# mLSTM state: decay and sum in one VectorE operation per head, with the decay repeated as the scale of ScalarE's copy

### What does this kernel compute?

```python
def step(carry, inp):
    C, n, m = carry
    ...
    s_qk = jnp.einsum('bhtk,bhsk->bhts', qb, kb) * jnp.exp(d - m_t[..., None])
    num = (jnp.einsum('bhts,bhsv->bhtv', s_qk, vb)
           + inter[..., None] * jnp.einsum('bhvk,bhtk->bhtv', C, qb))
    ...
    wa = jnp.exp(a - m_new[..., None])
    decay = jnp.exp(b_end + m - m_new)
    C_new = decay[..., None, None] * C + jnp.einsum('bhs,bhsv,bhsk->bhvk', wa, vb, kb)
    n_new = decay[..., None] * n + jnp.einsum('bhs,bhsk->bhk', wa, kb)
    return (C_new, n_new, m_new), h
```

### What does the change do?

VectorE no longer adds and multiplies `Cn` as two operations of 516 columns. For each head one operation multiplies the old `Cn` by the decay of the chunk and adds the update, read from PSUM; `Cn` is thus kept without the next chunk's decay. ScalarE's cast of `Cn` is split into four, one for each head, each of which applies the next chunk's decay as its scale. The semaphore between the old sum and multiply (`l_ct`) is gone, and what waited for it waits for the sum (`l_cadd`).

```diff
--- before.py
+++ after.py
@@ -131,7 +131,7 @@
     m_gate, m_gtok = sem("m_gate"), sem("m_gtok")
     g_v, g_a, g_p = sem("g_v"), sem("g_a"), sem("g_p")
     l_s, l_mask, l_ab, l_up = sem("l_s"), sem("l_mask"), sem("l_ab"), sem("l_up")
-    l_cadd, l_ct, l_cnb, l_wc = sem("l_cadd"), sem("l_ct"), sem("l_cnb"), sem("l_wc")
+    l_cadd, l_cnb, l_wc = sem("l_cadd"), sem("l_cnb"), sem("l_wc")
     l_hs, l_st, l_ag, l_den, l_rstd, l_nmr = (sem("l_" + n) for n in ("hs", "st", "ag", "den", "rstd", "nmr"))
     l_ln, l_xs, l_y = sem("l_ln"), sem("l_xs"), sem("l_y")
     l_yt, l_bk, l_sc = sem("l_yt"), sem("l_bk"), sem("l_sc")
@@ -679,10 +679,14 @@
             act.activation(out=TH_, in_=Fp, func=AF.Exp, bias=col(4)).then_inc(g_a, 1)
 
             def carry(c):
-                act.wait_ge(l_ct, c)
+
+                act.wait_ge(l_cadd, c)
                 if c >= 2:
                     act.wait_ge(l_ab, c - 1)
-                act.copy(out=Cnbb[c % 2][:], in_=Cn[:]).then_inc(l_cnb, 1)
+                for h in range(4):
+                    m = act.activation(out=Cnbb[c % 2][:, h, :], in_=Cn[:, h, :], func=AF.Copy,
+                                       scale=Ebc[:, 4 * c + h:4 * c + h + 1])
+                m.then_inc(l_cnb, 1)
 
             def norm(c):
                 act.wait_ge(l_nmr, c + 1)
@@ -830,15 +834,12 @@
 
                 dve.wait_ge(l_up, c + 1)
                 if c >= 1:
-                    dve.wait_ge(l_ct, c)
+                    dve.wait_ge(l_cadd, c)
                     dve.wait_ge(l_cnb, c)
-                upv = UPv
-                dve.tensor_tensor(out=Cn[:], in0=Cn[:], in1=upv, op=ALU.add).then_inc(l_cadd, 1)
-                if c + 1 < NT:
-                    dve.wait_ge(l_cadd, c + 1)
-                    dve.tensor_tensor(out=Cn[:], in0=Cn[:],
-                                      in1=Ebc[:, 4 * c + 4:4 * c + 8].unsqueeze(2).to_broadcast([128, 4, 129]),
-                                      op=ALU.mult).then_inc(l_ct, 1)
+                for h in range(4):
+                    m = dve.scalar_tensor_tensor(out=Cn[:, h, :], in0=Cn[:, h, :], scalar=Ebc[:, 4 * c + h:4 * c + h + 1],
+                                                 in1=UPv[:, h, :], op0=ALU.mult, op1=ALU.add)
+                m.then_inc(l_cadd, 1)
 
             def outputs(c):
                 abv = ABv
```

### Where does the old version spend its time?

How to read it: one execution, slowest core, us unless ns; L and a number is a source line. 1 busy time by engine, 2 the same in 40 slices (tenths; PEclk the granted TensorE clock), 3 DMA queues, 4 the chain that set the end, 5 groups by cost and what they waited for, 6 DMA issues and landing times. The chain is left out here.

```text
span 1540.8 us, 34592 instructions; the slowest of 8 cores (1526.9 to 1540.8 us)
## 1 busy us (share of the span) xinstructions
PE 1364.1 (89%) x11336; PEld 775.6 (50%) x11336; DVE 849.8 (55%) x2188; ACT 948.0 (62%) x1554; POOL 332.3 (22%) x464
## 2 busy tenths in 40 slices
PE   3777699978599999899998999989997899999997
PEld 2444355544355565555655556555564344444453
DVE  2988389999644432553335532355323555666664
ACT  4776477755436777677775767757687444444442
POOL 6652088877600001000010000010001100000000
PEclk9988699998699999999999999999999899999999
DMA  9971000033000003000030000030003713334423
GB/s 201 230 155 39 1 1 2 2 28 29 1 1 2 1 2 29 2 1 2 2 29 1 2 2 1 1 29 2 1 2 29 123 42 112 106 126 137 137 83 110
DMA packets 72572, 69.66 MB, mean 45 GB/s; under 512 B 30288, under 2 KB 64208, under 8 KB 72400
## 3 DMA queue, kind: packets, MB, share of 16 engines
q1 hardware_dynamic: 39120, 52.34, 10.9%
q0 software_dynamic: 33280, 15.10, 9.1%
HBM read 65.75 MB, written 16.78 MB: 54 GB/s over the span
## 5 line engine op out<-in xcount | busy, mean ns | idle before, releaser
L1104 ACT ACTIVATE pt<-psw 128x1024 bf16<-128x1024 f32 (+1 forms) x576 | 510.2, 966 | 180.9 <-PE psw L1042 176.8
L1059 PE MATMUL psw<-V,pt 128*128 128x129 bf16 x4224 | 343.9, 222 | 12.0 <-DVE osb L1157 6.4
L1059 PEld LDWEIGHTS psw<-V,pt 128*128 128x128 bf16 x4224 | 242.4, 98 | 136.7 <-issue 131.6
L1042 PE MATMUL psw<-qd,shared 64*128 64x512 bf16 (+3 forms) x1152 | 215.0, 367 | 6.5 <-ACT pt L1104 3.1
L1020 PE MATMUL psw<-hT,shared 128*128 128x512 bf16 x768 | 185.0, 386 | 10.2 <-POOL V L991 6.5
L994 POOL TENSOR_TENSOR dsm<-dsm,dmhalf 128x4 f32<-128x4 f32 x32 | 32.3, 1010 | 728.4 <-DVE dsm L1184 728.4
L367 PE MATMUL psw<-hT,wm_bf 128*128 128x512 bf16 x512 | 137.5, 417 | 7.4 <-ACT zs L629 3.6
L1345 PE MATMUL psw<-hT,shared 128*128 128x512 bf16 x512 | 123.5, 386 | 2.2 <-PEq L935 1.3
L1020 PEld LDWEIGHTS psw<-hT,shared 128*128 128x128 bf16 x768 | 71.8, 99 | 85.0 <-issue 18.0
L1042 PEld LDWEIGHTS psw<-qd,shared 64*128 64x128 bf16 x1152 | 59.7, 92 | 98.5 <-issue 51.8
L1214 DVE TENSOR_TENSOR pt<-pt,mask_bf 128x256 bf16<-128x256 bf16 x128 | 36.8, 289 | 103.1 <-ACT pt L1104 101.9
(11 more groups left out here) (202 smaller groups left out, 2134.7 us busy)
## 6 DMA issues: line engine op xcount, KB each, us to landing
hT<-x SPq DMA_DIRECT2D x32, 512.0 KB, 5.8
out<-hT SPq DMA_DIRECT2D x32, 512.0 KB, 3.3
shared<-w_in POOLq DMA_DIRECT2D x24, 256.0 KB, 7.4
kT<-x SPq DMA_DIRECT2D x9, 512.0 KB, 6.7
zs<-x SPq DMA_DIRECT2D x8, 512.0 KB, 6.5
scr<-x SPq DMA_DIRECT2D x8, 512.0 KB, 6.2
vc<-x SPq DMA_DIRECT2D x7, 512.0 KB, 5.0
shared<-w_kv POOLq DMA_DIRECT2D x8, 256.0 KB, 9.0
```

Of the source, the lines that this page charges most:

```text
L1042: x = pe.matmul(pair(s)[:, m, f:512], lhsT=keys(h, kb * 128, 128)[r, :], rhs=qdb[(8 * h + g) % NQ][r, f:512], start=True, stop=True, skip_ ...
L1059: x = pe.matmul(ps[4 + a // 3][:, (a % 3) * 129:(a % 3 + 1) * 129], lhsT=ptb[s % NP][:, m, t * 128:(t + 1) * 128], rhs=V1b[h % 2][:, kb, : ...
L1104: act.activation(out=ptb[s % NP][:, :, f:512], in_=pair(s)[:, :, f:512], func=AF.Exp).then_inc(d_exp, 1)
```

### How long did it take before?

| | |
|---|---|
| time, median of 3 runs | 1545.32 us (1540.52 to 1600.23) |
| profiled execution: its own time, its span | 1542.33 us, 1540.8 us |
| spans of the 8 cores | 1526.9 to 1540.8 us |
| whole span: PE, DVE, ACT, POOL busy | 89%, 55%, 62%, 22% |
| loop, 240 to 300 us: PE, DVE, ACT, POOL busy | 54.74, 56.15, 47.39, 52.76 of 60 us |
| loop, 300 to 350 us: PE, DVE, ACT, POOL busy | 37.94, 48.12, 28.04, 38.11 of 50 us |
| granted TensorE clock, 240 to 300, 300 to 350, 350 to 390 us | 1.00, 0.93, 0.87 |
| start of L407 in two ordinary chunks | 295.91 and 302.08 us |
| start of L839 in two chunks beside a weight transfer | 317.95 and 326.90 us |

### What happened to the run time?

Change in run time: -1.3%.

The changed kernel takes 1523.32 us (median of 4 runs) against 1542.92 us for the kernel before (median of 4): a ratio of 0.9872, 95% interval 0.9853 to 0.9891, so 19.6 us or 1.3% less. (In some runs of every kernel a part of the cores holds a lower clock over the whole span: the medians count all runs, the ratio above leaves out the one such run of each kernel, and the undisturbed ones took 1519.98 to 1524.09 us after and 1539.62 to 1545.32 us before.)

A forecast was written before the change was run, and what follows sets the result against it. Ordinary chunks (6.17 us) were held by TensorE's transposes, VectorE's gating and the next score products, so the gain lay in eight chunks beside weight transfers: 1545 less 14 gives 1531 us, range 1524 to 1542.

The forecast's parts named there:

- Where the gain lies: mLSTM loop: gain in the eight chunks beside GpSimd's weight transfers, about 14 us; almost nothing in an ordinary chunk.
- a ring that does not hold the state: Ordinary chunk, 6.17 us: transposes, VectorE's gating of 1.13 us, TensorE's 0.55 us wait, next score products; state update outside.
- What would wait instead: Chunks beside weight transfers: the tiny all-SBUF operation L865 waits for GpSimd's list, giving a chunk of about 7.1 us.
- the size of that chunk: Chunk beside a weight transfer: about 7.1 us after the change, where one took 8.95 us before.
- 8 x 1.7 us: Eight chunks beside GpSimd's weight transfers: 1.7 us saved in each, about 14 us in all.
- the waits of ScalarE and TensorE: Chunks beside transfers: ScalarE waited 22.0 us and TensorE 11.5 us for the decay multiply (L839).
- The clock: Chunks beside the weight transfers: some of the about 14 us gain is better clock, with no separate size.
- The rival, ScalarE as the new ring: Nearly full ScalarE sets the period: 0.5 us more in 28 chunks costs 14 us; no chance of its own given.
- the 1.65 us borrowed from the normalisation's four operations: ScalarE's cast of 0.62 us becomes four activations taking 1.65 us, raising ScalarE from 4.9 to about 5.9 us of 6.17.

### Why was the prediction right in kind and too small?

**The cause of the gain.** The old decay multiply, with both tensors in SBUF, was held up by GpSimd beside the eight weight transfers, for up to 4.63 us where its shortest run is 0.70 us, and what VectorE had to do behind it waited too: the value scaling and the moments, for which GpSimd's next steps wait. So each of these chunks was GpSimd's list of 6.25 us plus 2.70 us of VectorE's work; with the change the list is the same and 0.59 us is left (2.70 and 0.59 us from the end of GpSimd's skip product to the start of its normalisation). The new operations have one of their two tensors in PSUM and were not held once (330 to 349 ns, 128 of them). This was isolated: with the same four operations reading a constant from SBUF in place of PSUM the kernel took 1546.9 us, and the gain was gone; with the old pair of operations, nothing fused, but both reading PSUM, the loop took 195.3 us against 195.4 us of the changed kernel and 213.8 us of the kernel before. Fusing, the semaphore that fell away and VectorE's lighter load contributed nothing that these runs show.

**Where the gain lies: right.** The prediction put it in the eight chunks beside the transfers and gave an ordinary chunk almost nothing, because there TensorE's transposes, VectorE's gating and the next score products form a ring that does not hold the state. Ordinary chunks mostly take 6.17 us in both kernels, though VectorE is busy 0.8 us less in each (56.15 us of 60 before, time in which it was held included, 48.20 after). With the transfers moved behind the loop in both kernels, the loops are equal, 191.0 and 191.3 us.

**What would wait instead: right.** The prediction named the product of 4 columns in the moments, with both tensors in SBUF, as the next to be held. It is open for 1.88 us in one chunk and up to 2.47 us, until GpSimd's skip product ends, and GpSimd's own list then paces these chunks. That is why some of the stall remains: the changed kernel's loop is 4.1 us longer with the transfers than without (195.4 less 191.3).

**The step that failed: the size of that chunk.** The prediction took a chunk beside a transfer at 8.95 us, expected about 7.1 us with the 4-column product waiting for GpSimd's list, and priced the gain at 8 x 1.7 us, about 14 us. Eight such chunks, from one set of score products to the one eight chunks later, took 71.5 us before (308.26 to 379.77 us) and 53.5 us after (311.03 to 364.49 us), each on the slowest core of its profile: 8.94 and 6.68 us a chunk, 2.26 us each, 18.0 us of the 18.4 us that the loop lost. So the old chunk was right. The new one was put about 0.4 us too long: six of the eight took 6.84 us, and the first two hardly stretched at all (6.17 and 6.24 us). And 1.7 us was less than the difference of the prediction's own two figures, 1.85 us. It named the waits of ScalarE and TensorE, 22.0 and 11.5 us, but the path that set the chunk runs through neither: it is GpSimd's list and VectorE's multiply, value scaling and moments behind it, and the stretch behind the list fell from 2.70 to 0.59 us. How the 7.1 us were added up the prediction does not say, so which part of them was too long stays open.

**The rest of the miss.** Of the 7.7 us between 1531 and 1523.3 us, that term is 4.0 us. Another 2.1 us are the start: 1545 us was the median of three runs of the kernel before, and the median of four is 1542.9 us. The last 1.6 us lie outside the eight chunks, where the prediction priced nothing: 0.4 us in the rest of the loop, 0.8 us in the passage from the loop to the next part's first scores (39.7 to 38.9 us like for like), and the rest was not located.

**The clock: left unpriced, and outside these chunks.** The prediction expected some of the gain from a better clock and gave it no number. On one core the granted clock rose from 0.89 to 1.00 between 300 and 380 us. But the chunks beside the transfers were not set by TensorE: in the kernel before, one in which eight projection products took 2.96 us lasted 8.93 us from transfer to transfer, and one in which they took 1.89 us lasted 8.94 us. (A single slowed chunk took 9.30 us, and why was not settled.) The lower clock shows in the first chunk behind the transfers, which is set by TensorE again: before, on four of the eight cores, it lasted 7.9 us in place of 6.2 us, on core 0 at a granted clock of 0.84 between 381 and 390 us; on the slowest core, at 1.00, it took 6.23 us. How much of the 0.8 us behind the loop is clock was not separated.

**The rival, ScalarE as the new ring: not seen.** It was priced at 14 us. Four scaled copies take 1.27 us together, not the 1.65 us borrowed from the normalisation's four operations, so ScalarE rose by about 0.45 us a chunk, not by 1 (47.39 to 51.77 us busy of 60, 6.17 us to a chunk). With one plain cast in their place the loop took 196.3 us, against 196.2 us with the four, and chunks stayed at 6.17 us.

**The rule behind it.** The Trainium skill, page "SBUF — State Buffer", section "Who interferes with whom", says that a VectorE instruction with two inputs in SBUF contends with a GpSimd instruction that reads SBUF, and one with at most one SBUF input, outside the 2-port performance modes, does not. The traces agree in the pairs read: the multiply and the 4-column product stretched to 4.63 and 2.47 us, while the state operations (349 ns at most), the value scaling from PSUM (0.68 us) and the one-input moments (0.86 us for four) kept their times beside the same GpSimd work.

### What carries over to other kernels?

Before counting operations, look at the spread of one operation's durations: a maximum several times the minimum with the same shape (4.63 and 0.70 us here) is a sign that it is held, and the releaser is found by seeing which other engine's instruction ends where it ends. Giving such an operation one input from PSUM took it out of that contention here, with nothing fused. When a stall is taken away, ask which operation of the same kind comes next in the list, and find the path that sets the chunk before pricing it: here the work that VectorE did between the end of the hold and GpSimd's next step was worth the gain, while TensorE's lower clock cost nothing until the first chunk in which TensorE set the pace again.

### What did the runs show that was not expected?

The held multiply waited through several GpSimd instructions in a row: it was open for 4.63 us although the longest of them took 1.17 us, and ran only when the skip product had ended. In ordinary chunks it came in between two of GpSimd's instructions and took 0.70 to 1.68 us. In the kernel whose four operations read a constant from SBUF, two of the eight chunks beside a transfer escaped on the slowest core: there all four were done in 1.14 us, the last of them while GpSimd's transfer instruction was already running, and the one of the two that another transfer follows took 6.84 us instead of 8.54 us. What decides whether VectorE gets in between was not settled. The hold goes both ways: GpSimd's mask took 1.60 us instead of 1.16 us where it met the multiply.
